# A GLA decay gate whose 32-bit product becomes one 16-bit product over 128 rows, in a decoder layer on eight cores

## The chip, the cores and the metric

The program runs on the 8 cores of one Trainium2 chip. Every core works on its own part: 2048 prompt rows with a halo before them, and 128 rows of short samples. The metric is the device time of the slowest core, in microseconds (us). Three runs of the kernel before are shown: 2630.66, 2789.69 and 2930.21 us, median 2789.69.

## The reference, cut to what matters

One decoder layer has two branches: dilated attention and gated linear attention (GLA), which keeps a matrix state per head. The decay of that state comes from a projection of rank 16, taken back up to 512 channels. Only this part of the reference is touched:

```python
h = x @ w_in                                   # g_lr is 16 of its columns
logd = jax.nn.log_sigmoid((g_lr @ w_gk_b + b_gk).astype(jnp.float32)) / GLA_NORMALIZER
b = jnp.cumsum(gb, axis=2)                     # gb is logd of one block
S = jnp.exp(b_last)[..., None] * S + einsum(kb * exp(b_last - b), vb)
```

Everything else (queries, keys, values, output gate, norm, merge, feed-forward, the final layer with its per-layer inputs) is as before.

## The kernel before, in words

The program has stages, one after the other: the attention branch up to about 604 us, the GLA branch from there to about 1640 us, then the merge of the branches, the feed-forward and the last projection. Each engine has a function for each stage that lists its work in order by hand; engines meet through semaphores, and results of TensorE (PE) go through eight PSUM banks, of which five (`PR`) are taken in turn in the GLA stage.

The GLA stage runs over 64 tiles of 128 rows. 47 of them only carry the state forward (the halo and what is recomputed), the last 17 (`full(i)`, from tile 47) also give an output. For a tile PE does, in this order:

- `gate(i)` (L891): the product of the low-rank activations `glrT` (17 rows used of 32, 32 bits, the last of them a row of ones for the bias) with `wgk` (32x512, 32 bits);
- `value(i)` (L883, 16 matmuls of 128x512 in 16 bits), for output tiles also `out_gate`;
- `decays(i)` (L907, L911, L915): 32-bit sums over the rows of `spb`, which ScalarE (ACT) has made of the gate's result with Exp and Ln (L1072, L1074);
- `state(p)` of the tile before (L952), then `k_proj(i)` (L883 with `wkq`);
- for output tiles `outputs`, and at the end `turn_out(p)` (L959), eight transposes that wait for VectorE's (DVE's) normalised `onb` (L1291).

`low_rank(c)` (L877) makes the activations for a chunk of four tiles at once: eight matmuls of 512 columns that give 16 rows, which ACT copies to `glrT` (L1064). It stands at the end of the tile that is the last one of the chunk before, and the first `gate` of the new chunk waits for the copy. `glrT` is there once, so the copy waits for the last gate that read it.

16 sample units (`sample_unit`, one at tiles 5, 8, ... 44, and at 45 and 46) follow tiles and use the old state (`Sin`) and a key and value cache which GpSimd (POOL) loads in four transfers per unit, the later ones once PE has read the earlier contents. A unit starts with L974 on PE, which waits for DVE's masks (`qmb`, L1302) and ACT's copy of the state (`Sib`, L1169). The samples' own tile "s" stands after tile 3.

At the start of the stage SyncE loads the constants (`wgk`, `gnorm`, `um`, `useg`), POOL the weights; PE waits for the last constant, `useg`.

Of the kernel before, what the change touches and what calls it, by code (L numbers as in the profile page):

```python
# [7 lines left out]
BF16 = mybir.dt.bfloat16  # L8
# [206 lines left out]
def build_program():  # L215
# [7 lines left out]
    wdil_d = di("wdil", (3, 3, 128, 4096)); wlr_d = di("wlr", (128, 128)); wk_d = di("wk", (128, 4096)); wq_d = di("wq", (128, 4096))  # L223
    wv_d = di("wv", (128, 8192)); wg_d = di("wg", (128, 8192)); wm_d = di("wm", (8, 128, 3584)); wo_d = di("wo", (128, 8192))
    wu_d = di("wu", (NFC, 128, 2048)); wd_d = di("wd", (128, NFC * D)); wpg_d = di("wpg", (128, 8192)); wpp_d = di("wpp", (128, 2048))
    wgk_d = di("wgk", (32, 512)); gnorm_d = di("gnorm", (1, DV)); um_d = di("um", (128, 4 * 128)); useg_d = di("useg", (128, 17))
# [14 lines left out]
    with es:  # L241
# [49 lines left out]
        with ExitStack() as mid:  # L291
# [570 lines left out]

        def pe_gla(pe):
# [151 lines left out]

            low_rank(0)
            pl = None
            for i in range(NTL):
# [18 lines left out]
                if i % 4 == 3 and i + 1 < NTL and i != PREP_AT + 1:  # L1037
                    low_rank(i // 4 + 1)
                if pf:
                    turn_out(p)  # L1040
                if i == PREP_AT + 1:
# [4 lines left out]
                    low_rank(i // 4 + 1)  # L1046
# [7 lines left out]
        def act_gla(act):  # L1054
            a = act.i
            over_att(act)
            act.wait_ge(gset_ok, "ones")
# [120 lines left out]
            for i in range(NTL):  # L1178
# [33 lines left out]
        def dve_gla(dve):  # L1212
            v = dve.i
            over_att(dve)
            v.memset(onesb[:], 1.0); v.memset(glrT[:], 1.0)
            v.memset(Sst[:], 0.0).then_inc(*gset_ok.tick("ones"))
            dve.wait_ge(gset_ok, "ones"); dve.wait_ge(gconst_in, "all")
# [21 lines left out]
            def out_gate(i):  # L1239
                for h in range(2):  # L1240
                    dve.wait_ge(DONE, ("g", i, h))
                    if i != "s" and i - 2 >= F0:
# [3 lines left out]
                        *ggn_ok.tick((i, h)))  # L1246

# [87 lines left out]

            for i in range(NTL):
# [738 lines left out]
```

## Time and profile before

| what | us |
|---|---|
| runs shown, median (lowest to highest) | 2789.69 (2630.66 to 2930.21) |
| the profiled execution's own time | 2639.3 |
| span of its slowest core (7) | 2638.3 |
| spans of the eight cores | 2611.5 to 2638.3 |
| PE busy in the span | 2243.8 (85%) |
| DVE, ACT, POOL busy | 1309.8, 954.6, 217.5 |

The profiled execution is 150.4 us below the median and 8.6 us above the lowest of the three runs. "Busy" is the time in which an engine executes; a product of 32 bits is recorded on PE as two matmuls. The granted clock is given as a share of 2.4 GHz, so that 1.0 is 2.4 GHz and 0.5 is 1.2 GHz; over the span it is 0.925 on core 7 and 0.925 to 0.931 on all cores.

### The profile page before, as it was taken

The numbers are of one execution on the slowest core, as the hardware profiler recorded it, in microseconds if no ns is written. First come the engines' busy times: TensorE is split into PE (matmuls) and PEld (weight loads), VectorE is DVE, ScalarE is ACT, GpSimd is POOL, SyncE is SP. The second block draws the span as 40 slices with busy tenths as digits, with TensorE's granted clock in tenths as the row PEclk, the third lists the DMA queues.
The fourth block names the chain that finished last, engine by engine and source line by source line (L and its number), as shares of the span: only waits on it lengthen the run. The fifth ranks groups of instructions, "written<-read, shape, count | busy, mean of one in ns | idle before, by whom it ended". The sixth has DMA issues, their size and how long they took to land.

```text
span 2638.3 us, 46170 instructions; the slowest of 8 cores (2611.5 to 2638.3 us)
## 1 busy us (share of the span) xinstructions
PE 2243.8 (85%) x16932; PEld 1207.8 (46%) x16932; DVE 1309.8 (50%) x2448; ACT 954.6 (36%) x1717; POOL 217.5 (8%) x229
## 2 busy tenths in 40 slices
PE   4988997885798999997889886899868999949996
PEld 2655665652354554454444443444334444414442
DVE  2676785762333343333333333233585666627775
ACT  1343232331222332232455554122245555514443
POOL 1000000000000000000000000000230000003332
PEclk8998998996899999998898897999899999979998
DMA  9546324217175777768200000510343322162221
GB/s 170 117 100 137 76 72 91 58 34 138 34 144 125 150 150 156 152 140 173 49 1 1 1 1 10 96 33 15 110 170 77 58 38 35 31 155 63 75 68 50
DMA packets 67759, 221.22 MB, mean 84 GB/s; under 512 B 6962, under 2 KB 30258, under 8 KB 58068
## 3 DMA queue, kind: packets, MB, share of 16 engines
q0 software_dynamic: 31968, 138.48, 29.7%
q1 hardware_dynamic: 35572, 79.80, 8.6%
q8 instruction: 141, 2.31, 0.3%
q14 instruction: 78, 0.64, 0.1%
HBM read 317.01 MB, written 39.70 MB: 135 GB/s over the span
## 4 chain that ended last, share of the span: by engine, by line
PE 70%; DVE 11%; issue 7%; DMA 7%; ACT 4%; DVEq 0%; POOL 0%; SPq 0%; ACTq 0%; POOLq 0%
PE ps L883 18%; PE ps L1599 12%; PE ps L1395 8%; PE ps L1747 5%; PE ps L487 3%; PE ps L480 3%; PE ps L891 3%; PE ps L1778 2%; PE ps L907 2%; PE ps L911 2%; DVE sb_rtmp L675 2%; DVE sb_rtmp L676 2%; DMA sb_onT<-vb 2%; ACT sb_P L625 2%; DMA sb_smp<-lnp 1%
## 5 line engine op out<-in xcount | busy, mean ns | idle before, releaser
L1599 PE MATMUL ps<-sb_xT,sb_r 128*128 128x512 bf16 x1408 | 308.0, 379 | 0.0
L883 PE MATMUL ps<-sb_r,sb_xT 128*128 128x512 bf16 x1024 | 282.7, 439 | 0.0
L480 PE MATMUL ps<-sb_xa,sb_aw 128*128 128x256 bf16 (+1 forms) x2048 | 228.0, 270 | 24.3 <-DMA sb_xa<-xa 22.5
L1237 DVE CAST sb_vb<-ps 128x512 bf16<-128x512 f32 x64 | 44.3, 691 | 387.3 <-PE ps L883 387.3
L480 PEld LDWEIGHTS ps<-sb_xa,sb_aw 128*128 128x128 bf16 x2048 | 188.5, 99 | 60.5 <-issue 31.9
L1599 PEld LDWEIGHTS ps<-sb_xT,sb_r 128*128 128x128 bf16 x1408 | 137.1, 98 | 161.3 <-issue 0.7
L883 PEld LDWEIGHTS ps<-sb_r,sb_xT 128*128 128x128 bf16 x1024 | 107.4, 110 | 204.6 <-issue 128.1
L883 PE MATMUL ps<-sb_wkq,sb_xT 128*128 128x512 bf16 x648 | 154.8, 382 | 11.1 <-DVE sb_vb L1237 11.1
L487 PE MATMUL ps<-sb_aw,sb_xa 128*128 128x512 bf16 x576 | 138.3, 384 | 25.9 <-DVE sb_rtmp L676 25.8
L1283 DVE SCALAR_TENSOR_TENSOR sb_Sst<-sb_Sst,sb_eblT,ps 128x256 f32<-128x256 f32 x256 | 106.0, 476 | 65.7 <-PE ps L952 65.7
L1395 PE MATMUL ps<-sb_xT,sb_wm 128*128 128x512 bf16 x512 | 122.5, 383 | 11.6 <-DMA sb_wm<-wm 11.6
L675 DVE TENSOR_TENSOR sb_rtmp<-ps,sb_tab 128x512 f32<-128x512 f32 (+1 forms) x128 | 83.7, 654 | 84.8 <-PE ps L480 77.2
L1665 DVE SCALAR_TENSOR_TENSOR sb_cacc<-sb_attnT,sb_cw,sb_cacc 128x512 f32<-128x512 f32 x88 | 66.2, 752 | 104.5 <-ACT sb_cacc L1636 104.5
L728 DVE TENSOR_TENSOR sb_P<-sb_P,sb_mask 128x1024 bf16<-128x1024 bf16 x96 | 66.4, 692 | 86.6 <-ACT sb_P L625 86.6
L625 ACT ACTIVATE sb_P<-ps 128x1024 bf16<-128x1024 f32 x96 | 93.0, 1020 | 38.1 <-PE ps L498 37.9
L1072 ACT ACTIVATE sb_spb<-ps 128x512 f32<-128x512 f32 x65 | 38.8, 597 | 172.7 <-PE ps L891 172.5
L883 PEld LDWEIGHTS ps<-sb_wkq,sb_xT 128*128 128x128 bf16 x648 | 63.6, 98 | 80.8 <-issue 22.7
L1747 PE MATMUL ps<-sb_xT,sb_yT 128*128 128x512 bf16 x374 | 87.8, 385 | 10.5 <-DMA sb_xT<-wd 10.5
L1633 ACT COPY sb_attnT<-ps 128x512 f32<-128x512 f32 x88 | 51.6, 587 | 123.3 <-PE ps L1599 123.3
L891 PE MATMUL ps<-sb_wgk,sb_glrT 32*128 32x512 f32 x130 | 87.3, 756 | 9.7 <-ACT sb_glrT L1064 9.7
L487 PEld LDWEIGHTS ps<-sb_aw,sb_xa 128*128 128x128 bf16 x576 | 52.9, 98 | 89.9 <-issue 37.7
L617 ACT CAST sb_Vb<-ps 128x512 bf16<-128x512 f32 x51 | 29.9, 585 | 165.9 <-PE ps L487 165.9
(249 smaller groups left out, 3769.7 us busy)
## 6 DMA issues: line engine op xcount, KB each, us to landing
sb_xT<-xg POOLq DMA_DIRECT2D x16, 1024.0 KB, 10.4
sb_onT<-ka POOLq DMA_DIRECT2D x16, 1024.0 KB, 9.8
sb_onT<-va POOLq DMA_DIRECT2D x16, 1024.0 KB, 15.0
sb_r<-wu POOLq DMA_DIRECT2D x22, 512.0 KB, 5.1
sb_xa<-xa POOLq DMA_DIRECT2D x8, 1280.0 KB, 11.9
sb_onT<-kb POOLq DMA_DIRECT2D x16, 640.0 KB, 17.6
sb_onT<-vb POOLq DMA_DIRECT2D x16, 640.0 KB, 20.4
sb_aw<-wdil POOLq DMA_DIRECT2D x9, 1024.0 KB, 31.0
```

The source lines that it names most:

```text
L480: ins = t_.matmul(ps[:, a * 256:a * 256 + n], w[0][:, k, (2 * qd + a) * 128:(2 * qd + a + 1) * 128], src(k), start=k == 0, stop=k == 7)
L487: ins = t_.matmul(ps[:, 0:512], src(k), w[:, k, :], start=k == 0, stop=k == 7)
L625: a.activation(P[:, n % 2, i * 1024:(i + 1) * 1024], PS[key], AF.Exp, scale=0.125).then_inc(*PS.done(key))
L675: v.tensor_tensor(t4[:, 0:2], x, bc(cos), op=ALU.mult)
L728: v.tensor_tensor(p, p, m, op=ALU.mult).then_inc(*pm_ok.tick(("S", ck.n, s, i)))
L883: ins = t_.matmul(ps[:, 0:512], x_of(i, k), w(k), start=k == 0, stop=k == 7)
L891: t_.matmul(ps[:, 0:512], glrT[0:32, j * 128:(j + 1) * 128], wgk[0:32, :], start=True, stop=True).then_inc(*PS.full(("gk", i)))
L1283: ins = v.scalar_tensor_tensor(Sst[:, h, :], Sst[:, h, :], eblT[:, i % 2, h:h + 1], PS[key][:, e * 256:(e + 1) * 256], op0=ALU.mult, op1=A ...
L1395: ins = t_.matmul(ps[:, 0:n], wm[:, f % 3, k0 + k, :], src(k), start=k == 0, stop=k == nk - 1)
L1599: ins = t_.matmul(ps[:, 0:n], wu[:, f % 2, k, col:col + 128], xcols(k, c)[:, 0:n], start=k == 0, stop=k == 7)
L1665: v.scalar_tensor_tensor(acc, tap(0), cw[:, f, 0:1], acc, op0=ALU.mult, op1=ALU.add).then_inc(*cv1.tick((f, c)))
L1747: ins = t_.matmul(ps[:, 0:512], yT[:, f, rows(i)], w[:, h * 512:(h + 1) * 512], start=f == 0, stop=f == NFC - 1)
```

## The change

The gate's product is now of 16-bit numbers over 128 rows. Both factors are held as a high part (rounded to 16 bits) and a low part (what is left, rounded as well), in four blocks of 32 rows: blocks 0 and 1 of `glrT` hold the high part of the activations, blocks 2 and 3 the low part; blocks 0 and 2 of `wgs` hold the high part of the weights, blocks 1 and 3 the low part. One product over 128 rows so gives the sum of all four partial products. For this the weights `wlr` have 112 columns instead of 16, `wgk` has 128 rows and a column more (the bias that puts a one into row 16), ACT writes 112 rows of `glrT` with an Identity activation, and DVE then subtracts the rounded from the exact numbers on rows 64 to 111 (`low_rank` of DVE, new). DVE also makes `wgs` once at the start (`split_gate`, three operations). `glrT` has two halves in turn, and `low_rank(c)` stands at the end of tile 4c-2 instead of 4c-1, on PE, ACT and DVE.

```diff
-                wgk = T(st, "wgk", (32, 512)); ...
+                wgk = T(st, "wgk", (128, 513)); wgs = T(st, "wgs", (128, 512), BF16); ...
-                glrT = T(st, "glrT", (32, 512)); ...
+                glrT = T(st, "glrT", (128, 2, 512), BF16); ...
+        LR = [0, 1, "s"] + list(range(2, 16))
+        LR_SLOT = {c: n % 2 for n, c in enumerate(LR)}
+        last_gate = {c: [i for i in ["s"] + list(range(NTL)) if ("s" if i == "s" else i // 4) == c][-1] for c in LR}
+        LR_BEFORE = {c: last_gate[LR[n - 2]] if n >= 2 else None for n, c in enumerate(LR)}
+        LR_AFTER = {4 * c - 2: c for c in LR if c not in (0, "s")}
         def pe_gla(pe):
-                    ins = t_.matmul(ps[0:16, 0:n], wlr[:, k, :], src(k), start=k == 0, stop=k == 7)
+                    ins = t_.matmul(ps[0:112, 0:n], wlr[:, k, :], src(k), start=k == 0, stop=k == 7)
-                t_.matmul(ps[:, 0:512], glrT[0:32, j * 128:(j + 1) * 128], wgk[0:32, :], start=True, stop=True).then_inc(*PS.full(("gk", i)))
+                t_.matmul(ps[:, 0:512], glrT[:, LR_SLOT[c], j * 128:(j + 1) * 128], wgs[:], start=True, stop=True).then_inc(*PS.full(("gk", i)))
+            pe.wait_ge(wgs_ok, "all")
             low_rank(0)
-                if i % 4 == 3 and i + 1 < NTL and i != PREP_AT + 1:
-                    low_rank(i // 4 + 1)
+                if i in LR_AFTER:
+                    low_rank(LR_AFTER[i])
         def act_gla(act):
-                if c != 0:
-                    act.wait_ge(FULL, ("gk", GLR_BEFORE[c]))
-                a.copy(glrT[0:16, 0:n], PS[("lr", c)][0:16, 0:n]).then_inc(*PS.done(("lr", c)))
+                if LR_BEFORE[c] is not None:
+                    act.wait_ge(FULL, ("gk", LR_BEFORE[c]))
+                a.activation(glrT[0:112, LR_SLOT[c], 0:n], PS[("lr", c)][0:112, 0:n], AF.Identity, bias=wgk[0:112, 512:513]).then_inc(*glh_ok.tick(c))
         def dve_gla(dve):
+            def split_gate():
+                dve.wait_ge(gconst_in, "all")
+                v.tensor_copy(wgs[:], wgk[:, 0:512]).then_inc(*wgs_ok.tick("high"))
+                dve.wait_ge(wgs_ok, "high")
+                v.tensor_tensor(wgs[32:64], wgk[32:64, 0:512], wgs[32:64], op=ALU.subtract)
+                v.tensor_tensor(wgs[96:128], wgk[96:128, 0:512], wgs[96:128], op=ALU.subtract).then_inc(*wgs_ok.tick("all"))
+                dve.wait_ge(wgs_ok, "all")
+            def low_rank(c):
+                n = 128 if c in ("s", "x47") else 512
+                key = ("lr", c)
+                dve.wait_ge(FULL, key); dve.wait_ge(glh_ok, c)
+                low = glrT[64:112, LR_SLOT[c], 0:n]
+                v.tensor_tensor(low, PS[key][64:112, 0:n], low, op=ALU.subtract).then_inc(*PS.done(key))
                 k_decay(i)
+                if i in LR_AFTER:
+                    low_rank(LR_AFTER[i])
                 if pf:
                     norms(p)
```

PE's order around tiles 42 to 44, before the change (`sb_wkq` is the key projection that ends a tile, `sb_wlr` the low-rank product, `sb_glrT` the gate, `sb_r16` the values; the first row is tile 42's key projection):

```order
1076 L883 MATMUL ps<-sb_wkq,sb_xT 128x512 x8
1077 L891 MATMUL ps<-sb_wgk,sb_glrT 128x512
1078 L883 MATMUL ps<-sb_r16,sb_xT 128x512 x16
1079 L907 MATMUL ps<-sb_spb,sb_um 128x512
1080 L911 MATMUL ps<-sb_useg,sb_spb 128x1 x4
1081 L952 MATMUL ps<-sb_vb,sb_khat 128x256 x4
1082 L883 MATMUL ps<-sb_wkq,sb_xT 128x512 x8
1083 L877 MATMUL ps<-sb_xT,sb_wlr 16x512 x8
1084 L891 MATMUL ps<-sb_wgk,sb_glrT 128x512
```

And with the change, from the same key projection:

```order
1076 L893 MATMUL ps<-sb_wkq,sb_xT 128x512 x8
1077 L887 MATMUL ps<-sb_xT,sb_wlr 112x512 x8
1078 L901 MATMUL ps<-sb_wgs,sb_glrT 128x512
1079 L893 MATMUL ps<-sb_r16,sb_xT 128x512 x16
1080 L917 MATMUL ps<-sb_spb,sb_um 128x512
1081 L921 MATMUL ps<-sb_useg,sb_spb 128x1 x4
1082 L962 MATMUL ps<-sb_vb,sb_khat 128x256 x4
1083 L893 MATMUL ps<-sb_wkq,sb_xT 128x512 x8
1084 L901 MATMUL ps<-sb_wgs,sb_glrT 128x512
```

The low-rank product has moved up by a whole tile, from just ahead of the gate that needs it to ahead of the gate of tile 43, which reads the other half of `glrT`.

DVE's order in output tile 54, before (`sb_qt`, `sb_kt` and `sb_khat` are the decayed queries and keys, `sb_onb` the normalised output on which PE's transposes wait):

```order
1054 L1261 SCALAR_TENSOR_TENSOR sb_qt<-ps,sb_Eb 128x512
1055 L1283 SCALAR_TENSOR_TENSOR sb_Sst<-sb_Sst,sb_eblT,ps 128x256 x4
1056 L1269 TENSOR_TENSOR sb_kt<-ps,sb_Enb 128x512
1057 L1271 TENSOR_TENSOR sb_khat<-ps,sb_Ebl 128x512
1058 L1291 SCALAR_TENSOR_TENSOR sb_onb<-ps,sb_ssq,sb_ggn 128x256 x4
```

And with the change:

```order
1072 L1289 SCALAR_TENSOR_TENSOR sb_qt<-ps,sb_Eb 128x512
1073 L1311 SCALAR_TENSOR_TENSOR sb_Sst<-sb_Sst,sb_eblT,ps 128x256 x4
1074 L1297 TENSOR_TENSOR sb_kt<-ps,sb_Enb 128x512
1075 L1299 TENSOR_TENSOR sb_khat<-ps,sb_Ebl 128x512
1076 L1274 TENSOR_TENSOR sb_glrT<-ps,sb_glrT 48x512
1077 L1319 SCALAR_TENSOR_TENSOR sb_onb<-ps,sb_ssq,sb_ggn 128x256 x4
```

The new subtraction stands between the keys and the normalisation; it does so in tiles 50, 54 and 58.

## Rows read from the trace of the kernel before

**Rows 1.** The page's chain that ended last: shares of the span.

```profile
PE 70%; DVE 11%; issue 7%; DMA 7%; ACT 4%; DVEq 0%; POOL 0%; SPq 0%; ACTq 0%; POOLq 0%
PE ps L883 18%; PE ps L1599 12%; PE ps L1395 8%; PE ps L1747 5%; PE ps L487 3%; PE ps L480 3%; PE ps L891 3%; PE ps L1778 2%; PE ps L907 2%; PE ps L911 2%; DVE sb_rtmp L675 2%; DVE sb_rtmp L676 2%; DMA sb_onT<-vb 2%; ACT sb_P L625 2%; DMA sb_smp<-lnp 1%
```

**Rows 2.** Windows: length, busy PE, PEld, DVE, ACT, POOL; clock, DMA share, GB/s.

```profile
720.00:1200.00 480.00, 439.69 (x3669) 241.12 (x3666) 176.20 (x400) 138.61 (x251) 32.79 (x62) 0.96 0.69 144
1297.00:1630.00 333.00, 291.75 (x1434) 142.49 (x1434) 117.24 (x224) 184.86 (x363) 0.00 (x0) 0.89 0.00 1
```

**Rows 3.** Timeline of PE, one fast tile: start, us, line, operation, count.

```profile
1111.84 1.12 PE L891 MATMUL ps<-sb_wgk,sb_glrT 32*128 32x512 f32 x2
1112.89 3.63 PE L883 MATMUL ps<-sb_r,sb_xT 128*128 128x512 bf16 x16
1116.35 1.02 PE L907 MATMUL ps<-sb_spb,sb_um 128*128 128x512 f32 x2
...
1120.28 1.12 PE L891 MATMUL ps<-sb_wgk,sb_glrT 32*128 32x512 f32 x2
```

**Rows 4.** Timeline of PE after a sample unit.

```profile
1100.03 0.23 PE L1009 MATMUL ps<-sb_PTs,sb_smp 128*128 128x16 bf16 x2 [2.10 <-issue]
...
1100.35 2.07 PE L891 MATMUL ps<-sb_wgk,sb_glrT 32*128 32x512 f32 x2
1102.35 5.73 PE L883 MATMUL ps<-sb_r,sb_xT 128*128 128x512 bf16 x16
```

**Rows 5.** Line L891: durations (ns) of its records, and its wait.

```profile
L891 PE MATMUL ps<-sb_wgk,sb_glrT x130: 587/692/1217, 634.9 to 1609.5; 32*128 32x512 f32 x130
...
  ACT sb_glrT L1064: 9.7, 11
```

**Rows 6.** Chain in order of time, longest pieces: start, us, what.

```profile
814.97 6.02 PE ps L883 x16
...
1171.72 5.14 PE ps L883 x16
...
1299.80 5.95 PE ps L883 x16
...
1610.51 5.90 PE ps L883 x16
```

**Rows 7.** Timeline of all engines at the end of output tiles 49 and 51.

```profile
1320.48 0.61 PE L959 MATMUL ps<-sb_idb,sb_onb 128*128 128x128 bf16 x8 [3.17 <-DVE sb_onb L1291]
...
1362.89 0.68 DVE L1271 TENSOR_TENSOR sb_khat<-ps,sb_Ebl 128x512 bf16<-128x512 f32 x1
1363.49 1.65 DVE L1291 SCALAR_TENSOR_TENSOR sb_onb<-ps,sb_ssq,sb_ggn 128x256 bf16<-128x256 f32 x4
1364.03 0.58 ACT L1064 COPY sb_glrT<-ps 16x512 f32<-16x512 f32 x1 [0.90 <-PE ps L877]
1365.29 0.61 PE L959 MATMUL ps<-sb_idb,sb_onb 128*128 128x128 bf16 x8 [1.35 <-DVE sb_onb L1291]
```

**Rows 8.** Timeline of PE: units with and without a low-rank product; a gate behind one.

```profile
1092.69 0.60 PE L974 MATMUL ps<-sb_Sib,sb_qmb 128*128 128x256 bf16 x4 [1.76 <-ACT sb_Sib L1169]
...
1130.23 0.60 PE L974 MATMUL ps<-sb_Sib,sb_qmb 128*128 128x256 bf16 x4 [1.45 <-DVE sb_qmb L1302]
...
1146.83 1.09 PE L891 MATMUL ps<-sb_wgk,sb_glrT 32*128 32x512 f32 x2 [0.92 <-ACT sb_glrT L1064]
```

**Rows 9.** Start of the stage: timeline of PE, and DMA issues (KB, us to landing).

```profile
630.48 3.57 PE L877 MATMUL ps<-sb_xT,sb_wlr 128*16 128x512 bf16 x8 [26.70 <-DMA sb_useg<-useg]
...
sb_wkq<-wk POOLq DMA_DIRECT2D x1, 1024.0 KB, 13.2
sb_wkq<-wq POOLq DMA_DIRECT2D x1, 1024.0 KB, 19.6
```

**Rows 10.** The caches' last transfer (L830), to landing; and the chain at unit 14.

```profile
DMA to landing us min/median/max: 18.2/20.4/56.0
...
1208.52 22.58 DMA sb_onT<-vb
```

More of the change, by code:

```diff
@@ L222, in build_program @@
     xg_d = di("xg", (16, 128, 4096)); xr_d = di("xr", (NT, D))
-    wdil_d = di("wdil", (3, 3, 128, 4096)); wlr_d = di("wlr", (128, 128)); wk_d = di("wk", (128, 4096)); wq_d = di("wq", (128, 4096))
+    wdil_d = di("wdil", (3, 3, 128, 4096)); wlr_d = di("wlr", (128, 896)); wk_d = di("wk", (128, 4096)); wq_d = di("wq", (128, 4096))
     wv_d = di("wv", (128, 8192)); wg_d = di("wg", (128, 8192)); wm_d = di("wm", (8, 128, 3584)); wo_d = di("wo", (128, 8192))
     wu_d = di("wu", (NFC, 128, 2048)); wd_d = di("wd", (128, NFC * D)); wpg_d = di("wpg", (128, 8192)); wpp_d = di("wpp", (128, 2048))
-    wgk_d = di("wgk", (32, 512)); gnorm_d = di("gnorm", (1, DV)); um_d = di("um", (128, 4 * 128)); useg_d = di("useg", (128, 17))
+    wgk_d = di("wgk", (128, 513)); gnorm_d = di("gnorm", (1, DV)); um_d = di("um", (128, 4 * 128)); useg_d = di("useg", (128, 17))
     idf_d = di("idf", (128, 128)); flag_d = di("flag", (128, 1)); mask_d = di("mask", (128, 512)); pmask_d = di("pmask", (128, 18))
@@ L299, in build_program @@
             with ExitStack() as st:
-                wlr = T(st, "wlr", (128, 8, 16), BF16); wkq = T(st, "wkq", (128, 2, 8, 512), BF16)
+                wlr = T(st, "wlr", (128, 8, 112), BF16); wkq = T(st, "wkq", (128, 2, 8, 512), BF16)
                 wg = T(st, "wg", (128, 8, 1024), BF16)
-                wgk = T(st, "wgk", (32, 512)); gnorm = T(st, "gnorm", (128, DV)); um = T(st, "um", (128, 2, 2, 128)); useg = T(st, "useg", (128, 17))
+                wgk = T(st, "wgk", (128, 513)); wgs = T(st, "wgs", (128, 512), BF16); gnorm = T(st, "gnorm", (128, DV)); um = T(st, "um", (128, 2, 2, 128)); useg = T(st, "useg", (128, 17))
                 cau = T(st, "cau", (128, 2, 128), BF16); onesb = T(st, "onesb", (128, 128), BF16)
-                glrT = T(st, "glrT", (32, 512)); spb = T(st, "spb", (128, 2, 512))
+                glrT = T(st, "glrT", (128, 2, 512), BF16); spb = T(st, "spb", (128, 2, 512))
                 Eb = T(st, "Eb", (128, 512), BF16); Enb = T(st, "Enb", (128, 512), BF16); Ebl = T(st, "Ebl", (128, 2, 512), BF16)
@@ L861, in sp_gla @@
             q.dma_start(out=gsp_o, in_=Sst[:].rearrange("p h v -> p (h v)")).then_inc(*gsp_out.tick(0, 16))
+        glh_ok = sig("glh_ok"); wgs_ok = sig("wgs_ok")
+        LR = [0, 1, "s"] + list(range(2, 16))
[3 more added lines that the diff above has]
+        LR_AFTER = {4 * c - 2: c for c in LR if c not in (0, "s")}
         def pe_gla(pe):
@@ L1045, in pe_gla @@
                     pl = outputs("s")
-                    low_rank(i // 4 + 1)
                 if i in UNIT_AT:
@@ L1056, in act_gla @@
             over_att(act)
-            act.wait_ge(gset_ok, "ones")
+            act.wait_ge(gset_ok, "ones"); act.wait_ge(gconst_in, "all")
             def low_rank(c):
@@ L1190, in act_gla @@
                     state(p)
-                if i % 4 == 3 and i + 1 < NTL and i != PREP_AT + 1:
-                    low_rank(i // 4 + 1)
+                if i in LR_AFTER:
+                    low_rank(LR_AFTER[i])
                 if pf:
@@ L1196, in act_gla @@
                     low_rank("s"); gate("s"); value("s"); out_gate("s"); decays("s"); turn_qk("s")
-                    low_rank(i // 4 + 1)
                 if i in UNIT_AT:
@@ L1214, in dve_gla @@
             over_att(dve)
-            v.memset(onesb[:], 1.0); v.memset(glrT[:], 1.0)
+            def split_gate():
[5 more added lines that the diff above has]
+                dve.wait_ge(wgs_ok, "all")
+            v.memset(onesb[:], 1.0); v.memset(glrT[96:128], 1.0)
             v.memset(Sst[:], 0.0).then_inc(*gset_ok.tick("ones"))
-            dve.wait_ge(gset_ok, "ones"); dve.wait_ge(gconst_in, "all")
+            dve.wait_ge(gset_ok, "ones")
+            split_gate()
+            dve.wait_ge(gconst_in, "all")
             def spread_q():
@@ L1334, in sample_unit @@
                 ins.then_inc(*PS.done(key))
+            low_rank(0)
             for i in range(NTL):
@@ L1350, in dve_gla @@
                 k_decay(i)
+                if i in LR_AFTER:
+                    low_rank(LR_AFTER[i])
                 if pf:
@@ L1353, in dve_gla @@
                 if i == PREP_AT + 1:
-                    value("s"); out_gate("s"); q_decay("s"); k_decay("s"); causal("s")
+                    low_rank("s"); value("s"); out_gate("s"); q_decay("s"); k_decay("s"); causal("s")
                 if i in UNIT_AT:
@@ L1985 @@
     brg, brd = f(w_br_gla)[0], f(w_br_dil)[0]
-    wgk = np.zeros((32, 512), np.float32)
-    wgk[0:16] = f(w_gk_b)[0]; wgk[16] = f(b_gk)[0]
+    wgk = np.zeros((128, 513), np.float32)
+    wlr = np.zeros((D, 112), np.float32)
+    for n in range(4):
+        wgk[32 * n:32 * n + 16, 0:512] = f(w_gk_b)[0]
+        wlr[:, 32 * n:32 * n + 16] = wi[:, C_LR:C_LR + 16]
+    wgk[16, 0:512] = wgk[112, 0:512] = f(b_gk)[0]
+    wgk[16, 512] = 1.0
     wdil = np.stack([np.stack([rowsfirst(wi[:, C_DK + g * 512:C_DK + (g + 1) * 512][:, _PERM]), rowsfirst(wi[:, C_DV + g * 512:C_DV + (g + 1) * 512]),
@@ L1999 @@
     shared.update({
-        "wdil": wdil, "wlr": rowsfirst(wi[:, C_LR:C_LR + 16]), "wk": rowsfirst(wi[:, C_K:C_K + 512]), "wq": rowsfirst(wi[:, C_Q:C_Q + 512]),
+        "wdil": wdil, "wlr": rowsfirst(wlr), "wk": rowsfirst(wi[:, C_K:C_K + 512]), "wq": rowsfirst(wi[:, C_Q:C_Q + 512]),
         "wv": rowsfirst(wi[:, C_V:C_V + 1024]), "wg": rowsfirst(wi[:, C_G:C_G + 1024]), "wm": np.stack(wm), "wo": rowsfirst(f(w_out)[0]),
```

## The prediction

> **What bounds the kernel now.** I read the chain that ended last first: PE holds 70% of the span, and the gate's product, L891, has 3% of it for itself, some 79 us in 65 products [rows 1]. So the product is on the path. The windows say the same of the GLA stage: between 720 and 1200 us PE is busy for 439.69 of 480 us, DVE for 176.20 and ACT for 138.61, and DMA has a share of 0.69; between 1297 and 1630, where the 17 output tiles lie, PE has 291.75 of 333, and no DMA runs [rows 2]. The granted clock is 0.96 and 0.89 there: most of the time 2.4 GHz, with stretches at 1.2 GHz. The timeline of a fast tile then gives the slots: from the gate's start to that of the values behind it 1112.89 - 1111.84 = 1.05 us; the 16 value products take 1116.35 - 1112.89 = 3.46 us, 0.216 each; from gate to gate 8.44 us with no idle time on PE [rows 3]. A tile like this is only as short as PE's list.
>
> **The change, part by part.**
>
> 1. *The gate's slot.* The new product is of 16-bit numbers with 512 columns, 128 rows and 128 results, the shape of a value product, so I give it 0.22 us. Per gate that is 1.05 - 0.22 = 0.83 us at 2.4 GHz. What waits for it is ACT's Exp, then Ln, then the decays on PE; between gate and decays stand 3.46 us of value products, against two activations of about 0.6 us and their waits, so nothing new is late there. The gates of tiles 45 and 46 pay nothing: units 14 and 15 wait for the caches (22.58 us of DMA on the chain at the first [rows 10]), and PE's earlier arrival is lost in that. 63 x 0.83 = 52.3 us. Bound from above on this: the weight load ahead of the product does not overlap, which leaves a slot of about 0.4 us and 41 us.
>
> 2. *The slow clock around the gate.* After a unit the gate takes 2.07 us instead of 1.12, and the 16 value products behind it 5.73 instead of 3.63 [rows 4, 3]. The chain shows value groups of this kind at 6 units (6.02 us the first, 5.14 the last) and at the ends of 13 output tiles (5.95 the first, 5.90 the last) [rows 6]; summed over the 19 they are 107 us against 19 x 3.5 = 66 at 2.4 GHz, 41 us too long. Ahead of them stands each time a stretch in which PE does little: in output tiles 3.17 us of waiting for DVE's `onb`, eight transposes, then the 32-row gate [rows 7]; at units many short products, then the gate. Where tile 51's low-rank product fills that wait (1.35 us left [rows 7]), no slow group follows. The change cuts 0.83 us or more from the end of each such stretch. Even if every fall stays, a slow gate is 0.43 instead of 2.07, beyond term 1 a gain of up to 19 x 0.73 = 14, I take 12 as some gates are only partly slow (the median record is 692 ns, the longest 1217 [rows 5]). Of the 41 us of the value groups between none and all come back; I take half, 20, since the stretch in an output tile shrinks from some 4.8 to 4.0 us and does not vanish. Together 32 us, with the ends 12 and 53.
>
> 3. *The low-rank product a tile earlier.* It costs the same eight matmuls with 112 results instead of 16; a matmul's time goes by its 512 columns. What goes is the gate's wait for ACT's copy, 0.92 us [rows 8]; of the 11 such waits, 9.7 us in all [rows 5], those of chunk 0 and of "s" stay, some 8 us go. What comes: at units (tiles 14, 26, 38 instead of 11, 23, 35) DVE now does the subtraction ahead of the masks. It waits for ACT's copy (about 0.8 us after the product), subtracts (0.69, as the like operation on a bank [rows 7]) and then masks: some 2.1 us of wait on PE where 1.45 stood; the units that lose the product go from 1.76 to 1.45 [rows 8]. Net 1 us lost. In output tiles 50, 54 and 58 DVE stands at the subtraction with the normalisation queued behind it, and PE's transposes wait for that. Low-rank product 1.8 us after the key projection, copy 0.8, subtraction 0.7, normalisation 1.65 and 0.15 to PE: 5.1 us, against 3.2 in a tile of now, whether with the product (1.8 + 1.35) or without [rows 7]. 3 x 1.9 = 5.7 us lost, and the wait gets longer just there, which may bring a fall back. Net of the whole term: +1 us gained; ends -6 and +8.
>
> 4. *The start.* PE begins when `useg` lands [rows 9]. `wgk` grows from 64 to 257 KB in front of it, `wlr` from 32 to 224 KB; a load of 1024 KB moved the next landing by 19.6 - 13.2 = 6.4 us [rows 9], so 385 KB more is some 2.4 us. Then DVE rounds the weights and subtracts twice, three operations of at most 0.69 us with their waits, 2.3 us, and PE waits for it; chunk 0 and "s" each wait for the new subtraction, 0.8 and 0.5. In all 6 us lost; ends 2 (the extra bytes hide beside other queues' loads) and 10.
>
> 5. *At nothing:* the Identity in place of ACT's copy. It is covered by the idle time of ACT (138.61 busy of 480 us [rows 2]) and by the tile between product and gate; without that cover it would cost its 0.6 us per chunk. The Trainium skill (ScalarE: Activation LUTs, Table sets: the hidden batching unit) says that identity is in every table set, so that it brings no table load; no run here shows Identity on ACT. POOL's loads are late for nobody: the next `xT` chunk is now needed a tile earlier, three tiles or 25 us after its issue, and the caches' last transfer lands 20.4 us after issue in the median [rows 10], within the 33 us from unit to unit that remain of 35.
>
> Sum: 52 + 32 + 1 - 6 = 79 us, so 2639.3 - 79 = **2560 us**. This is against the profiled execution's own time, which lies 150.4 us below the median of the three runs shown and 8.6 above the lowest; of the median I make no use, as its three runs lie 300 us apart and their lowest agrees with the profile.
>
> **The rivals.**
>
> A. *Only the slots pay.* The falls of the clock stay where they are, or move to other gates in the same number, and the slot stays at 0.4. For it: the 3.2 us of waiting ahead of the transposes are untouched, and the subtraction adds to them in three tiles. Against: the stretch does get shorter. 41 + 12 - 6 - 6 = 41 us: 2598; with the slot at 0.22, 2587.
>
> B. *The caches become the bound.* Units come 2.5 us sooner, and a share of 0.69 for DMA goes to 0.75; if the loads, and not PE, then set the rhythm, the gates between tiles 5 and 44 lose what they gained, 40 x 0.83 = 33 us: 2593. For it: the waits at units 14 and 15. Against: 33 us of room for a transfer that takes 20.4 [rows 10].
>
> C. *The clock turns on the shorter gate, slower than before.* If the 1.05 us of the 32-bit product are what keeps the clock up between tiles, a product of a fifth of the length lets it fall in tiles that have no fall now. A fall costs 5.73 - 3.63 = 2.1 us on the values and 0.2 on the new gate, and more on what follows: about 2.9. It begins to decide above (52 + 12 - 5) / 2.9 = 20 more falls than now; in all the 46 tiles that have none it would be 133 us: 2639 - 59 + 133 = 2713. For it: nothing but the position of the falls beside the gate. Against: a fast tile has no idle time on PE at all, and losing the gate makes it only denser [rows 3]. The Trainium skill (TensorE: Matmul & The Clock Gate, What's actually happening) says that the slow state is the default and that activity releases it; the trace agrees, as the falls here come after waits and short products [rows 4, 7].
>
> D. *The product was not on the path*, or something beside it is as long: 2639 plus the start's 6, 2645. Against: no idle time in the fast tile.
>
> **How the numbers follow.** The forecast, between its bounds (52 + 12 - 5 - 10 = 49 at the low end of gain, 52 + 53 + 8 - 2 = 111 at the high one), has 0.75; A has 0.11, B 0.07, D 0.03, C 0.04. The ends of the terms don't come together, so I take 45 to 104 us of gain for the range: **2535 to 2595**, which leaves out D, C, the last of A, and a little below. A measurement of this kernel can tell 2% from no change, 53 us: below 2586.5 counts as faster. The forecast's cases give 0.72 of that, and A's better half 0.06: faster 0.78. The rest of the forecast, A, B and D give 0.18 for within 2%, and C 0.04 for slower.
>
> **What would show it.** Step 1: the gate one record per product, 65 instead of 130, with 0.22 us to the values behind it; a fast tile of 7.6 us instead of 8.44. Step 2: the granted clock between 1297 and the stage's end above 0.89, fewer value groups over 5 us. Step 3: no wait of the gate for `glrT` but for chunk 0 and "s"; waits of about 3.3 us instead of 1.35 behind the low-rank product in tiles 50, 54 and 58. Step 4: the first low-rank product some 4.7 us later after the stage's start than 26 us. Step 5: as many table loads on ACT as now. The prediction is wrong if the fast tile stays above 8 us, if the caches' landings have PE waiting before unit 14, or if the clock between 720 and 1200 us lies below 0.96.

## The result

The change makes the kernel faster: it takes 0.9723 of the time before (95% interval 0.967 to 0.9776), 2.8% less. The profiled execution took 2554.97 us, against 2639.3 before: 84.3 us less. In a later set beside other kernels the unaltered change gave 0.9762 (0.9705 to 0.9819). The medians of all runs, 2571.39 against 2713.74 us, say more (5.2%), but some executions of each kernel ran with one die at a lower clock, how many fell into either set is chance, and the ratios leave them out.

The page of the profile now shows the slowest core, core 4. I compare core 7 with core 7, which was the page before. Line L901 in the trace of the change, with durations in ns, and DVE's casts of the values, one per tile from the first to the last:

```profile
L901 PE MATMUL ps<-sb_wgs,sb_glrT x65: 376/379/634, 638.5 to 1526.4; 128*128 128x512 bf16 x65
```

```profile
L1258 DVE CAST sb_vb<-ps x64: 691/692/693, 644.1 to 1532.2; 128x512 bf16<-128x512 f32 x64
```

There are 65 records instead of 130 [rows 5], and none over 634 ns. The casts show the length of the tile stage: 1532.2 - 644.1 = 888.1 us. In the kernel before they run from 643.3 to 1616.5, 973.2 us. This span I use below for all kernels, as the median of the eight cores' own spans in one profiled execution of each kernel, because a core's start of the stage and the stages after it scatter more than a few us: **974.4 us before, 895.0 with the change**, 79.4 less. The cores lie between 969 and 979 and between 888 and 899. So the whole gain is in the tiles. The start of the stage got some 3.2 us longer (PE's wait ahead of its first low-rank product went from 15.5 to 18.7 us, medians of the cores), the stages behind it stayed.

Windows of core 7 in the change, columns as in [rows 2]:

```profile
720.00:1080.00 360.00, 327.08 (x3052) 198.57 (x3050) 154.21 (x345) 116.19 (x210) 27.49 (x52) 0.97 0.80 161
1300.00:1500.00 200.00, 170.90 (x923) 90.63 (x922) 75.87 (x142) 118.58 (x231) 0.00 (x0) 0.93 0.00 1
```

PE's share between the two marks is a little lower, the clock is 0.97 and 0.93 where [rows 2] had 0.96 and 0.89, and DMA's share is 0.80 instead of 0.69, since the same loads come in less time. These stretches are shorter than those of [rows 2]. Over 720 to 1200 us, which now takes in units 14 and 15 with their waits, the change has 0.95; over all its output tiles, 1234 to 1540 us, it has 0.92:

```profile
720.00:1200.00 480.00, 422.35 (x4151) 259.92 (x4150) 202.53 (x459) 151.04 (x277) 37.01 (x70) 0.95 0.82 164
1234.00:1540.00 306.00, 260.77 (x1391) 136.95 (x1389) 115.37 (x217) 180.46 (x351) 0.00 (x0) 0.92 0.00 1
```

A fast tile of the change, on PE, against [rows 3]:

```profile
1095.36 0.38 PE L901 MATMUL ps<-sb_wgs,sb_glrT 128*128 128x512 bf16 x1
1095.57 3.62 PE L893 MATMUL ps<-sb_r,sb_xT 128*128 128x512 bf16 x16
1099.03 1.02 PE L917 MATMUL ps<-sb_spb,sb_um 128*128 128x512 f32 x2
...
1102.86 0.38 PE L901 MATMUL ps<-sb_wgs,sb_glrT 128*128 128x512 bf16 x1
```

The gate's slot is 0.21 us, and from gate to gate it is 7.50 us instead of 8.44: 0.94 less, not 0.83. The chain of waits shows the value groups that still run slowly, 6 before the output tiles (the first of them behind the samples' tile "s", the others at units) and 14 in output tiles (the first and the last of each):

```profile
706.56 5.31 PE ps L893 x16
...
1087.31 4.38 PE ps L893 x16
...
1234.02 4.41 PE ps L893 x16
...
1526.98 4.70 PE ps L893 x16
```

The falls of the clock are about as many as before. [rows 6] counts 19, but the chain before has two more, behind tile "s" and at the first unit:

```profile
712.14 6.23 PE ps L883 x16
738.98 4.77 PE ps L883 x16
```

So it is 20 against 21. What follows each is shorter: 9 groups take over 5 us instead of 18, and together they are 26 us too long instead of 44, at 3.5 us for a fast one. The end of an output tile with the low-rank product, all engines, against tile 51 in [rows 7]:

```profile
1438.59 0.68 DVE L1299 TENSOR_TENSOR sb_khat<-ps,sb_Ebl 128x512 bf16<-128x512 f32 x1
1439.63 0.69 ACT L1074 ACTIVATE sb_glrT<-ps,sb_wgk 112x512 bf16<-112x512 f32 x1 [0.81 <-PE ps L887]
1440.42 0.70 DVE L1274 TENSOR_TENSOR sb_glrT<-ps,sb_glrT 48x512 bf16<-48x512 f32 x1 [1.15 <-ACT sb_glrT L1074]
1441.15 1.66 DVE L1319 SCALAR_TENSOR_TENSOR sb_onb<-ps,sb_ssq,sb_ggn 128x256 bf16<-128x256 f32 x4
1442.96 0.61 PE L969 MATMUL ps<-sb_idb,sb_onb 128*128 128x128 bf16 x8 [3.42 <-DVE sb_onb L1319]
```

DVE stands 1.15 us for ACT's copy, then subtracts, and only then normalises: PE waits 3.42 us behind the low-rank product where it waited 1.35.

### The profile page after: what moved, and what is told of

Its sections match the earlier page's. It is cut to its first block, busy times and chain, and to the rows that moved or that the text cites. A ratio compares the mean times of both kernels' runs of the same rounds, so it can differ in the third digit from the quotient of the medians.

```text
span 2553.9 us, 45870 instructions; the slowest of 8 cores (2538.2 to 2553.9 us)
## 1 busy us (share of the span) xinstructions
PE 2130.0 (83%) x16640; PEld 1201.0 (47%) x16867; DVE 1324.8 (52%) x2468; ACT 953.5 (37%) x1717; POOL 217.5 (9%) x229
## 3 DMA queue, kind: packets, MB, share of 16 engines
q8 instruction: 140, 2.29, 0.4%
## 4 chain that ended last, share of the span: by engine, by line
PE 68%; DVE 11%; issue 8%; DMA 7%; ACT 4%; DVEq 0%; POOL 0%; SPq 0%; ACTq 0%; POOLq 0%; another core or an unknown queue 0%
PE ps L893 17%; PE ps L1630 13%; PE ps L1426 8%; PE ps L1778 6%; PE ps L480 4%; PE ps L487 3%; PE ps L1809 3%; PE ps L917 2%; PE ps L921 2%; DVE sb_rtmp L675 2%; DVE sb_rtmp L676 2%; DMA sb_onT<-vb 2%; DMA sb_smp<-lnp 2%; ACT sb_P L625 2%; DMA kvk<-sb_stK 1%
## 5 line engine op out<-in xcount | busy, mean ns | idle before, releaser
L893 PE MATMUL ps<-sb_r,sb_xT 128*128 128x512 bf16 x998 | 263.5, 419 | 6.3 <-issue 2.3
L893 PE MATMUL ps<-sb_wkq,sb_xT 128*128 128x512 bf16 x624 | 149.8, 381 | 13.7 <-DVE sb_vb L1258 12.8
L487 PE MATMUL ps<-sb_aw,sb_xa 128*128 128x512 bf16 x519 | 126.5, 385 | 33.4 <-DVE sb_rtmp L676 31.2
L675 DVE TENSOR_TENSOR sb_rtmp<-ps,sb_tab 128x512 f32<-128x512 f32 (+1 forms) x128 | 83.7, 654 | 88.6 <-PE ps L480 82.1
L1664 ACT COPY sb_attnT<-ps 128x512 f32<-128x512 f32 x88 | 51.6, 587 | 123.5 <-PE ps L1630 123.5
L1778 PE MATMUL ps<-sb_wdA,sb_yT 128*128 128x512 bf16 x369 | 88.0, 387 | 4.1 <-DVE sb_yT L1686 3.7
L676 DVE TENSOR_TENSOR sb_rtmp<-ps,sb_tab 128x512 f32<-128x512 f32 (+1 forms) x128 | 82.9, 648 | 0.0
```

The source lines that it names most:

```text
L487: ins = t_.matmul(ps[:, 0:512], src(k), w[:, k, :], start=k == 0, stop=k == 7)
L675: v.tensor_tensor(t4[:, 0:2], x, bc(cos), op=ALU.mult)
L676: v.tensor_tensor(t4[:, 2:4], x, bc(sin), op=ALU.mult).then_inc(*PS.done(key))
L893: ins = t_.matmul(ps[:, 0:512], x_of(i, k), w(k), start=k == 0, stop=k == 7)
L1778: ins = t_.matmul(ps[:, 0:512], yT[:, f, rows(i)], w[:, h * 512:(h + 1) * 512], start=f == 0, stop=f == NFC - 1)
```

## The experiments

All times are given twice: as the ratio to the kernel before on the same chip, with its interval, and as the tile stage, the median of the cores as above. Beside them stand PE's busy and idle time in the tile stage, means of the eight cores, and the length of a fast tile, from gate to gate.

| kernel | ratio (95% interval) | tile stage, us | PE busy | PE idle | fast tile |
|---|---|---|---|---|---|
| before | 1 | 974.4 | 853.1 | 121.2 | 8.44 |
| low-rank product early, 32 bits | 0.9959 (0.9931 to 0.9987) | 961.6 | 853.5 | 108.9 | 8.44 |
| 32 bits over 128 rows | 0.9839 (0.9821 to 0.9857) | 931.9 | 809.3 | 123.5 | 8.22 |
| transposes later, 32 bits | 0.9713 (0.9638 to 0.9788) | 898.4 | 816.5 | 82.6 | 8.44 |
| five 16-bit products on 32 rows | 1.0074 (1.0049 to 1.0099) | 981.5 | 866.4 | 115.0 | 8.57 |
| five 16-bit products on 128 rows | 0.9877 (0.9845 to 0.991) | 938.9 | 820.5 | 117.9 | 8.36 |
| one 16-bit product on 32 rows | 0.9794 (0.9762 to 0.9825) | 916.4 | 789.3 | 126.9 | 7.70 |
| low-rank product late, 16 bits | 0.9745 (0.9692 to 0.9799) | 909.8 | 767.7 | 141.3 | 7.50 |
| **the change** | 0.9723 (0.967 to 0.9776) | 895.0 | 765.7 | 128.2 | 7.50 |
| subtraction later | 0.9659 (0.9595 to 0.9724) | 887.1 | 764.8 | 122.9 | 7.50 |
| transposes later | 0.9437 (0.9364 to 0.9509) | 827.5 | 742.0 | 84.2 | 7.50 |
| both later | 0.9426 (0.9362 to 0.949) | 822.6 | 741.4 | 80.7 | 7.50 |

Three causes can so be told apart: PE's idle time, the length of a fast tile (63 times its difference), and what is left of the busy time, which is what the slow clock costs. I take such a rest for an estimate, good to some 3 us. The whole stage on core 7, before, with five products on 128 rows, and with the change, columns as in [rows 2]:

```profile
643.30:1616.50 973.20, 854.34 (x6003) 446.95 (x6002) 351.18 (x767) 367.88 (x694) 39.13 (x74) 0.91 0.43 90
635.10:1573.80 938.70, 822.54 (x6199) 465.77 (x6198) 362.60 (x784) 369.10 (x694) 39.13 (x74) 0.93 0.47 93
644.10:1532.20 888.10, 765.16 (x5944) 439.42 (x5943) 362.66 (x784) 367.56 (x694) 39.12 (x74) 0.93 0.50 98
```

**Is it the length of the gate's slot, or what runs in it?** The theory of the prediction was that the shorter stretch ahead of the values gives the clock back. Five products in the place of one restore the length.

```diff
-                t_.matmul(ps[:, 0:512], glrT[:, LR_SLOT[c], j * 128:(j + 1) * 128], wgs[:], start=True, stop=True).then_inc(...)
+                for _ in range(5):
+                    ins = t_.matmul(ps[:, 0:512], glrT[0:128, LR_SLOT[c], j * 128:(j + 1) * 128], wgs[0:128, :], start=True, stop=True)
+                ins.then_inc(...)
```

> The changed kernel, with the gate's product done five times into the same bank (a slot of about 1.08 us on PE, as the 32-bit product had 1.05), on 128 rows. The result is the same. Theory L (what gives the clock back is the shorter stretch ahead of dense work, and a repeated 128-row product is dense work itself): the slots cost 65 x 0.86 = 56 us, less some 2 at units 14 and 15, and the falls of the clock stay as few and as short as in the change: about 54 us over the change. Rival S (the length of the slot alone brings the falls back): 54 us and 20 more, some 75, as slow as before or slower. In the output tiles: value groups of 4.4 us behind the gate by L, over 5.2 on average by S.

The tile stage is 43.9 us longer than the change's, less than either theory gave: the time of the added slots (65 x 0.86 = 56) is not even paid in full. So theory L is nearer, and rival S fell. The table says where the rest went: PE is busy for 54.8 us more, which is the added slots and nothing of the clock, and idle for 10.3 us less. Of these, 7.4 us are pauses inside units for which the profile names no releaser (10.3 us in the change, 2.9 here). At a single place of an output tile the slow stretch moves:

```profile
1324.92 1.01 PE L971 MATMUL ps<-sb_idb,sb_onb 128*128 128x128 bf16 x8 [3.18 <-DVE sb_onb L1321]
1325.73 2.25 PE L902 MATMUL ps<-sb_wgs,sb_glrT 128*128 128x512 bf16 x5
1327.81 3.62 PE L893 MATMUL ps<-sb_r,sb_xT 128*128 128x512 bf16 x16
```

The five products run at 1.2 GHz (2.25 us), and the values behind them already at 2.4 GHz (3.62 us). Here the slow stretch passes during the products that are there for nothing, and their own 1.0 us more offsets what the values gain. It is one of the best places of its kind: over the output tiles of the eight cores, the values behind five slow products take 4.0 us in the median (76 places, up to 5.1).

The same five products on 32 rows, where PE has as many columns to do (the low parts are left out of the gate):

```diff
-                    ins = t_.matmul(ps[:, 0:512], glrT[0:128, ...], wgs[0:128, :], start=True, stop=True)
+                    ins = t_.matmul(ps[:, 0:512], glrT[0:32, ...], wgs[0:32, :], start=True, stop=True)
```

> As the kernel with five products on 128 rows, but each on 32 rows (the low parts are left out of the gate). PE's slot is the same, only the rows differ. By the theory that rows count (a 32-row product is little activity to the clock, as in the kernel before), the falls come back: 15 to 25 us slower than with 128 rows, value groups behind the gate of 5.2 us and more in the output tiles. By the rival (only time counts, not rows): the same time as with 128 rows within 5 us.

It is 42.6 us slower in the tile stage than on 128 rows, more than the theory that rows count had asked for, and slower than the kernel before. The slots are not the same, although I had expected so: a fast tile is 8.57 us instead of 8.36, 13 us in 63 tiles. PE's busy time differs by 45.9, so some 33 us are the clock's. A place of the same kind in one of its output tiles:

```profile
1322.26 1.01 PE L971 MATMUL ps<-sb_idb,sb_onb 128*128 128x128 bf16 x8 [3.42 <-DVE sb_onb L1321]
1323.20 2.31 PE L902 MATMUL ps<-sb_wgs,sb_glrT 32*128 32x512 bf16 x5
1325.45 6.41 PE L893 MATMUL ps<-sb_r,sb_xT 128*128 128x512 bf16 x16
```

After 2.31 us of products on 32 rows the values still run slowly, 6.41 us. The clock has not come back by those products; nor had it by the 32-row product of [rows 4]. This is one of the slowest places: the median over the eight cores is 5.6 us (50 places, 4.9 to 6.4), against 4.0 on 128 rows.

**The rows alone, in the kernel before.** The 32-bit product gets 128 rows, the upper 96 of the weights zero, and nothing else changes.

```diff
-                t_.matmul(ps[:, 0:512], glrT[0:32, j * 128:(j + 1) * 128], wgk[0:32, :], start=True, stop=True).then_inc(...)
+                t_.matmul(ps[:, 0:512], glrT[:, j * 128:(j + 1) * 128], wgk[:], start=True, stop=True).then_inc(...)
-    wgk = np.zeros((32, 512), np.float32)
+    wgk = np.zeros((128, 512), np.float32)
```

> The kernel before with its 32-bit product over 128 rows instead of 32 (the upper 96 rows of the weights are zero, the result is the same; the low-rank product stays where it was). PE's slot stays about 1.05 us. By the theory that rows count for the clock: fewer and shorter falls, value groups behind the gate of 4.4 us in the output tiles instead of 5.2, 25 to 40 us faster than before. By the rival that the kind of number makes the difference, not the rows: the same time as before, within 5 us.

> The same kernel as rows128_32bit again, for an interval: its first set had one undisturbed run, 2591.54 us. By the theory that rows count for the clock, 0.980 to 0.985 of before; by the rival that they don't, 0.995 to 1.005.

0.9839 of before in the second set, and 42.5 us off the tile stage (42.2 in the first set): rows that hold zeros alone give more than half of the change's 79.4. PE is busy for 43.8 us less; 14 of these are the shorter fast tile (8.22 instead of 8.44), and some 30 the clock's. In its timeline the falls are still there, and at this place the clock is back within the value group's first products:

```profile
1332.84 1.08 PE L891 MATMUL ps<-sb_wgk,sb_glrT 128*128 128x512 f32 x2
1333.75 3.62 PE L883 MATMUL ps<-sb_r,sb_xT 128*128 128x512 bf16 x16
...
1352.10 1.01 PE L959 MATMUL ps<-sb_idb,sb_onb 128*128 128x128 bf16 x8 [3.18 <-DVE sb_onb L1291]
1352.90 2.02 PE L891 MATMUL ps<-sb_wgk,sb_glrT 128*128 128x512 f32 x2
1354.71 3.81 PE L883 MATMUL ps<-sb_r,sb_xT 128*128 128x512 bf16 x16
```

The values take 3.81 us behind a slow gate, where the kernel before has 5.95 at such a place [rows 6]. Over the output tiles of the eight cores the median behind a slow gate is 4.3 us (up to 5.4), against 5.7 before (5.0 to 6.1). The first two rows, of a place without a fall, show a second part: a fast slot is 1333.75 - 1332.84 = 0.91 us, and 1.05 on 32 rows [rows 3].

**One product on 32 rows**, in 16 bits (the low parts are left out of the gate):

```diff
-                t_.matmul(ps[:, 0:512], glrT[:, LR_SLOT[c], ...], wgs[:], ...)
+                t_.matmul(ps[:, 0:512], glrT[0:32, LR_SLOT[c], ...], wgs[0:32, :], ...)
```

> The changed kernel with one 16-bit product on 32 rows instead of 128 (the low parts are left out of the gate). By the theory that the slot goes by the columns and a product this short does not matter to the clock: the same time as the change, within 3 us, a slot of 0.22 us. By the rival that 128 rows are what gave the clock back: 10 to 20 us slower than the change.

21.4 us slower in the tile stage than on 128 rows, where the rival had 10 to 20, but not all of that is the clock's: PE is busy for 23.6 us more, and a fast tile is 7.70 us instead of 7.50, so that some 11 us are the clock's. The intervals of the two ratios overlap. The slot is not 0.22 us but 0.31, with 0.42 us ahead of its weight load, as in a fast tile of its trace, weight loads shown:

```profile
1113.26 1.89 PE L893 MATMUL ps<-sb_wkq,sb_xT 128*128 128x512 bf16 x8
1115.08 0.09 PEld L902 LDWEIGHTS ps<-sb_wgs,sb_glrT 32*128 32x128 bf16 x1 [0.42 <-issue]
1115.08 0.38 PE L902 MATMUL ps<-sb_wgs,sb_glrT 32*128 32x512 bf16 x1
1115.39 3.14 PEld L893 LDWEIGHTS ps<-sb_r,sb_xT 128*128 128x128 bf16 x16 [0.23 <-issue]
1115.39 3.63 PE L893 MATMUL ps<-sb_r,sb_xT 128*128 128x512 bf16 x16
```

The 32-row product begins 1115.08 - 1113.26 = 1.82 us after the key projection (1102.86 - 1101.13 = 1.73 in the change), with the start of its weight load, and the values begin with the start of theirs: neither load is ahead of its product. That is 0.09 + 0.10 us per tile, some 12 us in 64 tiles.

**The low-rank product, early or late.** First the move alone, in the kernel before:

```diff
-                glrT = T(st, "glrT", (32, 512))
+                glrT = T(st, "glrT", (32, 2, 512))
-                if i % 4 == 3 and i + 1 < NTL and i != PREP_AT + 1:
-                    low_rank(i // 4 + 1)
+                if i in LR_AFTER:
+                    low_rank(LR_AFTER[i])
```

> The kernel before (32-bit product, 32 rows) with only the move: the low-rank product at the end of tile 4c-2, two halves of glrT. No subtraction by DVE here. By the theory that the move hides the gate's waits for the copy: 8 waits of 0.92 us go, less 1.5 us more wait at three units: 5 to 8 us faster than before. Rival: the low-rank product at its old place also kept the clock up (it filled the wait ahead of the transposes in tiles 51, 55, 59, as it now does in 50, 54, 58), so nothing else changes: 0 to 3 us.

0.9959, and 12.8 us off the tile stage: more than the 5 to 8 expected. It is all idle time (12.3 us less), PE's busy time stays (853.5 against 853.1), so the clock has no part in it. In the mean of the cores PE waits 0.6 us for `glrT` instead of 8.9, the 8 us expected, and its unnamed pauses inside units fell from 7.0 to 3.7 us. Then the change with the move undone:

```diff
-        LR_AFTER = {4 * c - 2: c for c in LR if c not in (0, "s")}
+        LR_AFTER = {4 * c - 1: c for c in LR if c not in (0, "s")}
```

> The changed kernel with the low-rank product back at the end of tile 4c-1, everything else kept (two halves, DVE's subtraction). By the theory that moving it a tile earlier hides the copy and the subtraction: each of 8 chunks without a unit behind it waits for ACT's 0.69 and DVE's 0.69 with their waits, 1.7 us, and output tiles 51, 55, 59 lose as much as 50, 54, 58 do now: 13 us slower than the change, as far as the clock does not move. Rival: it makes no difference (under 4 us), since the gate's wait is swallowed by others.

The tile stage is 14.8 us longer, about the 13 expected; the ratio of the whole (0.9745) cannot be told from the change's.

**DVE's subtraction behind what others wait for.**

```diff
-                if i in LR_AFTER:
+                if i in LR_AFTER and i not in UNIT_AT and not pf:
                     low_rank(LR_AFTER[i])
                 if pf:
                     norms(p)
+                if i in LR_AFTER and pf:
+                    low_rank(LR_AFTER[i])
             def sample_unit(b, i):
                 sample_masks(b)
+                if i in LR_AFTER:
+                    low_rank(LR_AFTER[i])
```

> The changed kernel with DVE's subtraction put behind the normalisation in output tiles 50, 54, 58 and behind the masks at the units of tiles 14, 26, 38 and 46. By the theory that it delays PE there (3.42 us of wait behind the low-rank product instead of 1.35, 2.3 instead of 1.45 at a unit): 3 x 2 + 3 x 0.8 = 8 us faster than the change. Rival (the wait is made up further on, or the clock takes it back): within 2 us of the change.

7.9 us off the tile stage, as expected; the two ratios' intervals overlap. The waits of PE in the change (first pair) and here (second pair), core 7, in total, times, longest:

```profile
PE ps L969 <- DVE sb_onb L1319: 57.8, 18, 3.4
PE ps L984 <- DVE sb_qmb L1330: 25.5, 15, 2.3
```

```profile
PE ps L969 <- DVE sb_onb L1319: 51.9, 18, 3.3
PE ps L984 <- DVE sb_qmb L1330: 16.2, 11, 1.6
```

**Is it the wait ahead of the transposes?** PE and ACT do `turn_out` of a tile behind the next tile's gate and values.

```diff
-                if pf:
-                    turn_out(p)
                 gate(i)
                 value(i)
+                if p - 1 >= F0:
+                    turn_out(p - 1)
                 if pf:
                     turn_qk(p)
-                ps = PS.take(pe, ("ONT", i), (7,)).bitcast(BF16)
+                ps = PS.take(pe, ("ONT", i), PR).bitcast(BF16)
```

> The changed kernel with the output's eight transposes of a tile moved behind the next tile's gate and values on PE and ACT (in a bank of the five in turn). The 3.18 us in which PE waits for DVE's normalisation are then filled. By the theory that this stretch of waiting, transposes and gate is what lets the clock fall in the output tiles: 15 x 3.18 = 48 us of waiting go, and with them nearly all 14 falls there, some 1.3 us each: 60 to 68 us faster than the change, granted clock over 0.97 there. Rival (DVE and ACT bound the output tile at once): 10 to 30 us faster, with a new wait ahead of the decays or scores.

67.5 us off the tile stage, at the upper end of the theory: 44.0 us of PE's idle time and 23.7 of its busy time. No new wait took their place. PE in such a tile:

```profile
1305.18 0.38 PE L901 MATMUL ps<-sb_wgs,sb_glrT 128*128 128x512 bf16 x1
1305.40 3.62 PE L893 MATMUL ps<-sb_r,sb_xT 128*128 128x512 bf16 x16
1308.85 0.61 PE L969 MATMUL ps<-sb_idb,sb_onb 128*128 128x128 bf16 x8
...
1320.85 0.38 PE L901 MATMUL ps<-sb_wgs,sb_glrT 128*128 128x512 bf16 x1
```

From gate to gate it is 15.67 us, with no idle time. The same edit in the kernel before:

> The kernel before with the output's transposes moved behind the next tile's gate and values, nothing else. By the theory that the wait ahead of the transposes together with the 32-row gate is what lets the clock fall in the output tiles: the 3.2 us of wait go 12 to 15 times, and the 13 falls with them, (12 x 3.2 =) 38 to 48 us and 30 us: 65 to 80 us faster than before, as much as the change itself without a line of it. Rival (the 32-row product lets the clock fall on its own): 40 to 50 us faster, with falls left.

76.0 us off the tile stage (974.4 to 898.4), with a granted clock of 1.00 on core 7 in the stretch where [rows 2] had 0.89:

```profile
1300.00:1500.00 200.00, 197.25 (x1105) 103.64 (x1104) 92.49 (x178) 142.98 (x286) 0.00 (x0) 1.00 0.00 1
```

Of the gain, 38.6 us are idle and 36.6 us busy time. The rival that the 32-row product lets the clock fall by itself is out: without the wait and the transposes ahead of it nothing falls in the output tiles. Which of these two lets the clock fall is not shown, as the edit moves both. This edit alone is worth as much as the whole change. Together with the change's, both moves:

> The changed kernel with both moves: transposes behind the next tile's values, DVE's subtraction behind normalisation and masks. By the theory that the two stretches are separate at the units only, and that with the transposes moved nobody waits at once for DVE's subtraction in the output tiles: 2 to 3 us faster than the kernel with the transposes moved alone. By the rival that the subtraction still delays the output tiles: 8 us faster than that.

4.9 us less than the transposes alone, between the two expectations and near the cores' scatter; the ratios can't be told apart. At 0.9426 and 0.9437 both are clearly faster than the change.

**The change once more:**

> The changed kernel once more, unaltered, beside the others on one chip, as the measure for them: 0.972 of the time before by what its first runs gave; between 0.967 and 0.976.

0.9762, just outside what was expected, with a tile stage of 896.5 us: 1.5 from the first.

## Why the prediction was right or wrong

**The time it gave.** 2560 us lies close to the runs (2571.39 in the median), and the sum, 79 us off, was 3.0% of the profiled execution, where the measured ratio says 2.8%. The step that failed is the one that set this sum against the runs. It took the profiled execution's 2639.3 us for the time before, wrote that it made "no use" of the median, and gave the result as the time of the kernel. Read against the median, 2789.69 us then and 2713.74 by now, 2560 us announces 8.2% or 5.7%, at least twice what was measured. With three runs that lie 300 us apart, the forecast had to be carried over as a ratio, 0.97 of whatever the runs give, and the text should have said so. That the sum itself came out so near is in part luck, as its terms missed in both directions: slots 59 us for 52, clock some 28 for 32, waits in the tiles 7 lost for 1 gained, the start 3 lost for 6.

**Step 1, the slot: right, the size too small.** Forecast 0.83 us per gate, 52 us; measured 0.94 in a fast tile, 63 x 0.94 = 59. The difference is in the rows: the kernel before had a gap ahead of its 32-row product's weight load and another ahead of the next one, which I counted in the second case only (1.05 us) and not in the first.

**Step 2, the slow clock: the size was near, the reason was wrong.** Forecast 32 us, for the stretch being 0.83 us shorter. PE is busy for 87.4 us less than before, 59 of them by the fast tile, so some 28 are the clock's. On core 7 the slow value groups gave back 18 us where I had 20; my 41 us for them left two groups out, it was 44. But the shorter slot is not what did it, once there are 128 rows. With the 32-bit product kept, the rows alone are worth some 30 us of clock; going from there to the change, or from five products on 128 rows to one, the busy time falls by 43.6 and 54.8 us, which is what a fast tile gives (63 x 0.72 = 45 and 63 x 0.86 = 54), and nothing of the clock. On 32 rows the shorter slot does count: one 16-bit product instead of the 32-bit one takes 63.8 us off the busy time, of which the fast tile explains 47, so some 17 are the clock's, and the rows then add some 11. Taken in either order the two end at the same 28 us, so what each is worth depends on the other. Rival C, which had the shorter gate cost clock, fell: there are no more falls than before.

**Step 3, the low-rank product: the wrong sign.** Forecast +1 us net; PE's idle time in the tiles rose by 7.0 us. The gate's wait for `glrT` fell by 7.8 us (8 forecast). But the wait for `onb` rose by 6.2 us in the mean of the cores (5.7 forecast), those at the start of the units by 4.5 (1 forecast), the first wait for the values by 1.3, and the unnamed pauses inside units by 3.3, for which I had no term. The three waits of the forecast alone make a net loss of 3 us. Where the subtraction stands costs 7.9 us by the experiment. In the output tile the forecast of 3.3 us of wait was 3.42, and at the unit 2.1 was 2.29.

**Step 4, the start: too dear.** Forecast 4.7 us up to the first low-rank product, measured some 3.2 between the medians of the cores; the weights' rounding took 0.43, 0.68 and 0.69 us, and the added bytes were mostly hidden, as the start waits on some cores for `useg` and on others for the weights of the keys. On core 7 the three steps are visible as the wait's new name:

```profile
633.16 3.63 PE L887 MATMUL ps<-sb_xT,sb_wlr 128*112 128x512 bf16 x8 [29.11 <-DVE sb_wgs L1231]
```

**Step 5, at nothing: right.** Identity took 0.69 us instead of the copy's 0.58, and there are as many table loads on ACT as before (19, 18, 18, 17 and three single ones). The Trainium skill (ScalarE: Activation LUTs, Table sets: the hidden batching unit) says that identity is in every table set; the trace of the change agrees, with no load added. Of the rivals, A (only the slots pay) fell by the clock, some 28 us, B (the caches) fell: their last transfer landed 21.6 us after issue in the median instead of 20.4, and PE waited for it on core 7 only twice, 3.6 us in all. On none of the eight cores did PE wait for them before unit 14. D fell with the fast tile. One sign of being wrong that the text had named did appear: the clock between 720 and 1200 us is 0.95, below 0.96. The stretch is fixed in time and now holds the waits of units 14 and 15; up to 1160 us, ahead of them, it is 0.97.

What stays open: what PE's pauses inside the units are, for which the profile names no releaser. They make 7.0 us before, 10.3 in the change and 2.9 with five products on 128 rows, and no experiment here was aimed at them.

## What to carry to other kernels

When a small product stands next to a place where TensorE has just waited, look at how many rows it uses: here a product on 32 of 128 rows did not bring the clock back, and neither its weight load nor the next one ran ahead, so that even zeros in the other rows paid (42.5 us). Before making such a product shorter, ask whether the wait ahead of it can be filled by moving work of the next tile in front of the dependent work; here that alone was worth as much as the change. And when the runs of a kernel lie far apart, give a forecast as a ratio.

## What the runs showed of the hardware

The granted clock had two levels, 1.2 and 2.4 GHz, and what it did behind a wait depended on the rows of what ran. Behind five slow 16-bit products on 32 rows (2.31 us) the next 16 products took 5.6 us in the median, behind five on 128 rows (2.25 us) 4.0 us; a fast group takes 3.62. In 32 bits the medians were 5.7 us on 32 rows and 4.3 on 128, of which 96 were zeros. I had expected the time alone to matter. A fast 32-bit product of 512 columns takes a slot of 1.05 us on 32 rows and 0.91 us on 128. A 16-bit one takes 0.31 us on 32 rows and 0.21 on 128. The Trainium skill (TensorE: Matmul & The Clock Gate, Why this matters for your kernels) says that a single product on 32 rows takes the same time as one on 128; between others of 128 rows it takes 0.1 us more here, and I go by the measurement.
